# Differential attention over two sets of three score banks, with the division moved to the drain

## The diff under test

The scores of a unit now fill three banks without a gap: those of the first softmax bank 0 and half of bank 1, those of the second the other half of bank 1 and bank 2. There are two such sets, used in turn. The four score matmuls alternate between the softmaxes, and a semaphore holds back the second write into the shared bank. TensorE's order is now: first four pieces of unit u turned, values of u-1, last two pieces of u turned (through the same bank 6), scores of u+2. VectorE's order is: maxima of u+1, then weighing of u. The weighing is one pass, first exponential plus ratio times the second, with the ratio from `lam` and both sums; the division by the first sum is done when a block of outputs leaves PSUM, and the squares and their sums are taken there, block by block. Both copies of turned weights are ScalarE's.

```diff
--- before.py
+++ after.py
@@ -1044,85 +1044,95 @@
     scale = 32 ** -0.5
     keys = S + 2 * P
     units = [(b, h) for b in range(TB) for h in range(4)]
+    pr, wT = (x[:].rearrange("p k n -> p (k n)")[:, 0:n * keys].rearrange("p (u i n) -> p u i n", u=2, n=keys)
+              for x, n in ((core.free, 4), (core.hT, 2)))
     with stage(core, "diff") as s:
-        free = core.free[:].rearrange("p k n -> p (k n)")
-        pr, wt = (free[:, 2 * i * keys:2 * (i + 1) * keys].rearrange("p (a n) -> p a n", a=2) for i in range(2))
-        wT = s.sb("weights_turned", [P, 2, keys])
         o = s.sb("out", [P, TB * 4, 64])
         sq = s.sb("squares", [P, TB * 4, 64])
         ss, rt, ri = (s.sb(x, [P, TB * 4]) for x in ("sum_squares", "root", "inverse_root"))
-        mx, nm, den, rd, lr = (s.sb(x, [P, 2, 2]) for x in ("max", "neg_max", "sums", "inverse", "scaled_inverse"))
-        scored, maxed, exped, weighed, turned, copied_a, copied_v, pved, chain_v, drained, meaned, rooted = (
-            s.sem(x) for x in ("scored", "maxed", "exped", "weighed", "turned", "copied_a", "copied_v", "pved", "chain_v",
-                               "drained", "meaned", "rooted"))
+        mx, nm = (s.sb(x, [P, 2, 2]) for x in ("max", "neg_max"))
+        den, rd, ratio = s.sb("sums", [P, 2, TB * 4]), s.sb("inverse", [P, 4]), s.sb("ratio", [P, 2, 2])
+        scored, maxed, exped, weighed, turned, copied, pved, chain_v, drained, meaned, rooted, shared = (
+            s.sem(x) for x in ("scored", "maxed", "exped", "weighed", "turned", "copied", "pved", "chain_v",
+                               "drained", "meaned", "rooted", "shared_bank"))
+
+        def scores(u):
+
+            return PS[:, 3 * (u % 2):3 * (u % 2) + 3, :].rearrange("p a n -> p (a n)")
 
         @s.block.tensor
         def _(pe):
             def score(u):
                 b, h = units[u]
-                for i in range(2):
+                if u >= 2:
+                    pe.wait_ge(exped, 2 * (u - 1))
+                at = 3 * (u % 2)
+                for i, bank, c0, k0, n in ((0, 1, 0, S, 2 * P), (1, 2, 0, 2 * P, S), (0, 0, 0, 0, S), (1, 1, 2 * P, 0, 2 * P)):
+                    part = slice(64 * (h % 2) + 32 * i, 64 * (h % 2) + 32 * i + 32)
+                    if i and bank == 1:
+                        pe.wait_ge(shared, u + 1)
+                    mm = nc.tensor.matmul(PS[:, at + bank, c0:c0 + n], qT[part, h // 2, b * P:(b + 1) * P], kT[part, h // 2, k0:k0 + n],
+                                          start=True, stop=True, tile_position=(64 * (h % 2) + 32 * i, 0))
+                    if not i and bank == 1:
+                        mm.then_inc(shared, 1)
+                mm.then_inc(scored, 1)
+
+            def turn_weights(u, n0, n1):
+                if n0:
+                    pe.wait_ge(copied, 2 * u + 1)
+                else:
+                    pe.wait_ge(weighed, u + 1)
                     if u:
-                        pe.wait_ge(exped, 2 * (u - 1) + i + 1)
-                    part = slice(64 * (h % 2) + 32 * i, 64 * (h % 2) + 32 * i + 32)
-                    q = qT[part, h // 2, b * P:(b + 1) * P]
-                    pos = (64 * (h % 2) + 32 * i, 0)
-                    nc.tensor.matmul(PS[:, 2 * i, :], q, kT[part, h // 2, 0:S], start=True, stop=True, tile_position=pos)
-                    nc.tensor.matmul(PS[:, 2 * i + 1, 0:2 * P], q, kT[part, h // 2, S:keys], start=True, stop=True,
-                                     tile_position=pos).then_inc(scored, 1)
-
-            def turn_weights(u):
-                pe.wait_ge(weighed, u + 1)
-                if u >= 1:
-                    pe.wait_ge(copied_a, u)
-                    pe.wait_ge(copied_v, u)
-                for i in range(6):
-                    mm = nc.tensor.transpose(PS[:, 4 + i // 4, (i % 4) * P:(i % 4 + 1) * P],
-                                             wt[:, u % 2, i * P:(i + 1) * P], core.ident)
+                        pe.wait_ge(copied, 2 * u)
+                for n in range(n0, n1):
+                    mm = nc.tensor.transpose(PS[:, 6, (n - n0) * P:(n - n0 + 1) * P], pr[:, u % 2, 0, n * P:(n + 1) * P], core.ident)
                 mm.then_inc(turned, 1)
 
             def values(u):
                 b, h = units[u]
-                pe.wait_ge(copied_a, u + 1)
-                pe.wait_ge(copied_v, u + 1)
-                if h == 0 and b >= 2:
-                    pe.wait_ge(drained, b - 1)
+                pe.wait_ge(copied, 2 * u + 2)
+                if h == 0 and b:
+                    pe.wait_ge(drained, b)
                 for i in range(6):
                     if i < TB:
                         val = proj[:, i, OFF["cv"] + 64 * h:OFF["cv"] + 64 * h + 64]
                     else:
                         val = projc[:, i - TB, 512 + 64 * h:512 + 64 * h + 64]
-                    mm = nc.tensor.matmul(PS[:, 6 + b % 2, 64 * h:64 * h + 64], wT[:, u % 2, i * P:(i + 1) * P], val,
+                    mm = nc.tensor.matmul(PS[:, 7, 64 * h:64 * h + 64], wT[:, u % 2, 0, i * P:(i + 1) * P], val,
                                           start=i == 0, stop=i == 5)
                 mm.then_inc(pved, 1)
 
             score(0)
+            score(1)
+            for u in range(len(units)):
+                turn_weights(u, 0, 4)
+                if u:
+                    values(u - 1)
+                turn_weights(u, 4, 6)
+                if u + 2 < len(units):
+                    score(u + 2)
+            values(len(units) - 1)
+
+        @s.block.scalar
+        def _(act):
+            def exps(u):
+                act.wait_ge(maxed, u + 1)
+                if u >= 2:
+                    act.wait_ge(turned, 2 * (u - 1))
+                for i in range(2):
+                    nc.scalar.activation(pr[:, u % 2, i, :], scores(u)[:, i * keys:(i + 1) * keys], ACT.Exp, bias=nm[:, u % 2, i:i + 1],
+                                         scale=scale, accum_out=den[:, i, u:u + 1]).then_inc(exped, 1)
+
+            exps(0)
             for u in range(len(units)):
                 if u + 1 < len(units):
-                    score(u + 1)
-                turn_weights(u)
-                if u:
-                    values(u - 1)
-            values(len(units) - 1)
-
-        @s.block.scalar
-        def _(act):
-            def copy(u):
-                act.wait_ge(turned, u + 1)
+                    exps(u + 1)
+                act.wait_ge(turned, 2 * u + 1)
                 if u >= 2:
                     act.wait_ge(pved, u - 1)
-                nc.scalar.copy(wT[:, u % 2, 0:4 * P], PS[:, 4, :]).then_inc(copied_a, 1)
-
-            for u in range(len(units)):
-                act.wait_ge(maxed, u + 1)
-                if u:
-                    act.wait_ge(weighed, u)
-                for i in range(2):
-                    flat = PS[:, 2 * i:2 * i + 2, :].rearrange("p a n -> p (a n)")[:, 0:keys]
-                    nc.scalar.activation(pr[:, i, :], flat, ACT.Exp, bias=nm[:, u % 2, i:i + 1], scale=scale,
-                                         accum_out=den[:, u % 2, i:i + 1]).then_inc(exped, 1)
-                if u:
-                    copy(u - 1)
-            copy(len(units) - 1)
+                nc.scalar.copy(wT[:, u % 2, 0, 0:4 * P], PS[:, 6, :]).then_inc(copied, 1)
+                act.wait_ge(turned, 2 * u + 2)
+                nc.scalar.copy(wT[:, u % 2, 0, 4 * P:keys], PS[:, 6, 0:2 * P]).then_inc(copied, 1)
             act.wait_ge(meaned, 1)
             nc.scalar.activation(rt[:], ss[:], ACT.Sqrt).then_inc(rooted, 1)
 
@@ -1130,39 +1140,40 @@
         def _(v):
             link = Chain(v, chain_v)
 
-            def copy(u):
-                v.wait_ge(turned, u + 1)
+            def top(u):
+                v.wait_ge(scored, u + 1)
+                link(nc.vector.tensor_reduce(mx[:, u % 2, :], scores(u).rearrange("p (i n) -> p i n", i=2), AX.X, ALU.max))
                 if u >= 2:
-                    v.wait_ge(pved, u - 1)
-                nc.vector.tensor_copy(wT[:, u % 2, 4 * P:keys], PS[:, 5, 0:2 * P]).then_inc(copied_v, 1)
+                    v.wait_ge(exped, 2 * (u - 1))
+                nc.vector.tensor_scalar(nm[:, u % 2, :], mx[:, u % 2, :], -scale, None, ALU.mult).then_inc(maxed, 1)
+
+            def weigh(u):
+                v.wait_ge(exped, 2 * (u + 1))
+                link(nc.vector.reciprocal(ratio[:, u % 2, 0:1], den[:, 1, u:u + 1]))
+                link(nc.vector.scalar_tensor_tensor(ratio[:, u % 2, 1:2], ratio[:, u % 2, 0:1], lam[:, 0:1], den[:, 0, u:u + 1],
+                                                    ALU.mult, ALU.mult))
+                nc.vector.scalar_tensor_tensor(pr[:, u % 2, 0, :], pr[:, u % 2, 1, :], ratio[:, u % 2, 1:2], pr[:, u % 2, 0, :],
+                                               ALU.mult, ALU.add).then_inc(weighed, 1)
 
             def drain(b):
+                link(nc.vector.reciprocal(rd[:], den[:, 0, 4 * b:4 * b + 4]))
                 v.wait_ge(pved, 4 * (b + 1))
```

(46 more changed lines are left out.)

## What the kernel has to compute

```python
def _diff_core(q1, q2, k1, k2, v, lam):
    scale = C_DQ ** -0.5
    p1 = jax.nn.softmax(jnp.einsum('bqhd,bkhd->bhqk', q1, k1).astype(jnp.float32) * scale, axis=-1)
    p2 = jax.nn.softmax(jnp.einsum('bqhd,bkhd->bhqk', q2, k2).astype(jnp.float32) * scale, axis=-1)
    w = p1 - lam * p2
    return jnp.einsum('bhqk,bkhe->bqhe', w.astype(v.dtype), v)

def diff_attn(q1, q2, k1, k2, v, lam):
    Bn, Lq, H, dq = q1.shape
    nb = Lq // BLK
    qb1 = q1.reshape(Bn, nb, BLK, H, dq).swapaxes(0, 1)
    qb2 = q2.reshape(Bn, nb, BLK, H, dq).swapaxes(0, 1)
    out = lax.map(lambda qs: _diff_core(qs[0], qs[1], k1, k2, v, lam), (qb1, qb2))
    return out.swapaxes(0, 1).reshape(Bn, Lq, H, v.shape[-1])

def diff_out(o, gsub, lam_init):
    Bn, L, H, dv = o.shape
    return (rmsnorm(o, gsub) * (1.0 - lam_init)).reshape(Bn, L, H * dv)
```

## The kernel as it stood

| what | us |
|---|---|
| median of three runs (lowest, highest) | 3244.61 (3244.48, 3246.24) |
| the profiled execution's own time | 3246.29 |
| its span in the trace | 3244.4 |
| first score matmul of the stage | 369.34 |
| last copy of an output block out of PSUM begins | 486.83 |
| first matmul of the stage behind it | 493.75 |
| in between: squares of all outputs (128x1024), their sums | 1.23, 1.22 |

### Profiler output for the unedited kernel

The page is one execution under the profiler, slowest core; times in us unless marked ns, Lnnn a source line. Parts: engine busy times, 40 slices in busy tenths (PEclk is TensorE's granted clock), DMA queues, the critical chain, the costliest instruction groups (busy, mean ns, idle before and its releaser), DMA issues. The chain is left out here.

```text
span 3244.4 us, 30792 instructions
## 1 busy us (share of the span) xinstructions
PE 2604.3 (80%) x11817; PEld 2134.0 (66%) x11817; DVE 1517.8 (47%) x1922; ACT 1131.5 (35%) x1423; POOL 213.3 (7%) x208
## 2 busy tenths in 40 slices
PE   3665996849997587896777998979886687889988
PEld 1554773647776465675666887867776566668877
DVE  4317554448886435544333554212366442355522
ACT  3212333117775322433323442132333143144421
POOL 0002000010000000000000000031154000000000
PEclk7886757859999795788898999989866788989999
DMA  4224104259998220003202332222200041033322
GB/s 158 77 62 153 62 1 168 65 195 349 392 392 299 102 95 1 1 14 118 94 14 66 104 91 91 78 78 91 81 1 2 26 147 51 13 96 100 92 84 85
DMA packets 249319, 339.88 MB, mean 105 GB/s; under 512 B 14304, under 2 KB 125672, under 8 KB 249192
## 3 DMA queue, kind: packets, MB, share of 16 engines
q1 hardware_dynamic: 242208, 315.27, 28.8%
q10 hardware_dynamic: 4680, 14.49, 1.2%
q0 software_dynamic: 2304, 8.39, 0.7%
HBM read 305.60 MB, written 32.51 MB: 104 GB/s over the span
## 5 line engine op out<-in xcount | busy, mean ns | idle before, releaser
L147 DVE TENSOR_TENSOR weight_slots_rounded<-weight_slots,weight_slots_rounded 128x2048 fp32r<-128x2048 f32 (+1 forms) x155 | 347.7, 2250 | 757.7 <-ACT weight_slots_rounded L137 757.7
L137 ACT CAST weight_slots_rounded<-weight_slots 128x2048 fp32r<-128x2048 f32 (+1 forms) x170 | 317.5, 1875 | 813.9 <-DMA weight_slots<-in_ffn_w_down 179.4
L383 PE MATMUL psum<-weight_slots_rounded,features_high_rounded 128*128 128x512 f32 (+1 forms) x1600 | 494.2, 391 | 46.2 <-PEq L192 35.2
L2166 PE MATMUL psum<-features_high_rounded,weight_slots_rounded 128*128 128x512 f32 x1408 | 437.8, 392 | 1.5 <-PEq L192 1.5
L383 PEld LDWEIGHTS psum<-weight_slots_rounded,features_high_rounded 128*128 128x128 f32 x1600 | 303.3, 192 | 109.7 <-issue 48.3
L383 PE MATMUL psum<-weight_slots_rounded,features_low_rounded 128*128 128x512 f32 (+1 forms) x800 | 312.1, 390 | 0.0
L2166 PEld LDWEIGHTS psum<-features_high_rounded,weight_slots_rounded 128*128 128x128 f32 x1408 | 266.9, 190 | 57.8 <-issue 2.0
L2166 PE MATMUL psum<-features_low_rounded,weight_slots_rounded 128*128 128x512 f32 x704 | 275.9, 392 | 0.0
L1445 DVE TENSOR_TENSOR weight_slots_rounded<-weight_slots,experts_weights_high 128x2048 fp32r<-128x2048 f32 x102 | 232.3, 2290 | 53.9 <-ACT experts_weights_high L1378 53.0
L383 PE MATMUL psum<-weight_slots_rounded,ffn_hidden_high 128*128 128x512 f32 x704 | 219.7, 393 | 19.3 <-PEq L192 19.3
L1378 ACT CAST experts_weights_high<-weight_slots 128x2048 fp32r<-128x2048 f32 x102 | 194.1, 1906 | 84.5 <-DMA weight_slots<-in_w_gate 24.6
(11 more groups left out here) (568 smaller groups left out, 4220.4 us busy)
## 6 DMA issues: line engine op xcount, KB each, us to landing
weight_slots<-in_ffn_w_up SPq DMA_DIRECT2D x88, 512.0 KB, 5.1
weight_slots<-in_w_gate SPq DMA_DIRECT2D x34, 1024.0 KB, 9.8
weight_slots<-in_w_up SPq DMA_DIRECT2D x34, 1024.0 KB, 9.8
weight_slots<-in_w_down SPq DMA_DIRECT2D x34, 1024.0 KB, 8.7
weight_slots<-in_w_ada SPq DMA_DIRECT2D x24, 1024.0 KB, 5.2
weight_slots<-in_ffn_w_down SPq DMA_DIRECT2D x20, 1024.0 KB, 5.0
weight_slots<-in_xa_w_kv SPq DMA_DIRECT2D x16, 1024.0 KB, 5.1
weight_slots<-in_hgrn_w_in SPq DMA_DIRECT2D x16, 1024.0 KB, 5.2
```

The source lines that it names most:

```text
L137: self.nc.scalar.copy(self.hi(n, shape), self.raw(n, shape)).then_inc(self.rounded, 1)
L147: eng.tensor_tensor(self.lo(n, shape), self.raw(n, shape), self.hi(n, shape).bitcast(F32), ALU.subtract).then_inc(self.split, 1)
L383: mm = nc.tensor.matmul(core.PS[:, 4 * half + b, 0:cols], a, wt, start=k == 0 and i == 0, stop=k == last_k and i == 2)
L2166: mm = nc.tensor.matmul(bank(m, g), wt, a[:, k, :], start=k == 0 and x == 0, stop=k == KT - 1 and x == 2)
```

## On the chip

The kernel now needs 1.4% more time.

| | before | after |
|---|---|---|
| median (lowest to highest), us | 3244.73 (3244.48 to 3246.24) | 3290.69 (3289.46 to 3292.22) |
| span of the profiled execution, us | 3244.4 | 3290.0 |
| first score matmul of the stage | 369.37 | 370.14 |
| first matmul of the stage behind it | 493.79 | 537.57 |
| the stage, by difference | 124.4 | 167.4 |

The ratio of the times is 1.0141, with a 95% interval of 1.0123 to 1.0158: the changed kernel is slower by 46 us. The stage itself is 43.0 us longer. Of the rest of the 45.6 us between the two spans, 0.8 lies ahead of the stage and 1.8 behind it, where the two kernels do the same work. The two rows of starts are those of the matmuls; the weight loads ahead of them start 0.03 or 0.04 us earlier.

The account below looks back on a forecast made before the run. TensorE was taken to set the pace, now waiting for VectorE's maxima and weighing in each unit. Gap +48, start and last unit about -3, tail about -1.6, alternating scores -1 give +42 us: 3287 us, range 3274 to 3296.

Parts of the forecast that it names:

- TensorE sets the pace before the change, so VectorE's saved pass and copy are worth nothing: Middle of the stage: TensorE busy 20.00 of 20.00 us, 6.89 us a unit; VectorE's saved pass and copy were hidden.
- The new order leaves a gap of 3.4 us per unit: Between scores of u+1 and turning of u: maxima 1.76 us, small operations, weighing 1.02; a unit becomes 10.3 us.
- Fourteen units pay it, +48 us: Over the stage: fourteen units each pay the gap of about 3.4 us, adding 48 us.
- About 3 us come back at the start and in the last unit, and 1.6 in the tail: Stage ends: early second scores and no last weighing wait, about -3 us; three blocks' squares leave the tail, about -1.6.
- The alternating score matmuls save 1 us: TensorE's scores: alternating matmuls between the softmaxes may overlap better, put at -1 us.
- The copies on ScalarE and the single turning bank: Turning of the weights: the forecast sum held no term for these copies or the one bank.
- The way to the other side, a full granted clock: TensorE in the stage: full clock makes its work about 3.5 us a unit, kernel about 3240 us; no separate chance given.

## Looking back

### Why the kernel became slower, and how the prediction stood

**The main cause** is VectorE's new order: it takes the maxima of unit u+1 ahead of the weighing of unit u. TensorE turns the weights of u right after the scores of u+1. So VectorE cannot weigh before those scores are complete, and TensorE has nothing to do while VectorE takes the maxima and weighs. In the trace TensorE waits 3.43 to 3.50 us for the weighing in nearly every unit, and a unit takes 10.29 or 10.36 us instead of 6.88. In one unit near the end it waits 3.87 us and the unit takes 10.72; no run tells why. With this order alone turned round, the kernel took 3259.12 us instead of 3290.69, and the stage 137.5 us instead of 167.4. With ScalarE's first copy moved ahead of the exponentials as well, it took 3242.09 us against 3247.79 of the kernel before beside it (ratio 0.9987, 0.9974 to 1.0000), and the stage 118.9 us against 124.4. ScalarE's order alone changed nothing (168.1 us of stage, in one run).

The loss, by the starts of TensorE's turnings in the two traces (a drain is the copy of a block of outputs out of PSUM):

| stretch of the stage | before, us | after, us | difference |
|---|---|---|---|
| first scores to turning of unit 0 | 8.39 | 7.03 | -1.36 |
| unit 0 to unit 1 | 6.88 | 8.77 | +1.89 |
| units 1 to 14, 13 steps | 89.46 | 134.36 | +44.90 |
| unit 14 to the last drain | 12.73 | 11.91 | -0.82 |
| last drain to the next stage | 6.96 | 5.36 | -1.60 |
| sum | 124.42 | 167.43 | +43.01 |

The forecast was 3287 us, within 3274 to 3296; the kernel took 3290.69. Its steps stood as follows.

- **TensorE sets the pace before the change, so VectorE's saved pass and copy are worth nothing.** Held. TensorE was busy for 20.00 of 20.00 us. With both orders put right, and the pass and the copy still saved, the unit was only 0.10 us shorter (6.78 against 6.88). In the changed kernel, though, the weighing lies in TensorE's gap. A second pass, 0.62 us in the trace before, would there have made each unit longer by about as much, some 9 us in fourteen units; this is an estimate from that row, and no run tests it.
- **The new order leaves a gap of 3.4 us per unit, made of the maxima, three small operations and one weighing pass.** Held: 3.43 to 3.50 us in the trace from unit 1 to unit 13. From the start of the maxima (434.08) to the turning (437.47) it is 3.39 us. That the maxima are inside the gap was shown apart from the rest: when they were taken twice, the gap grew to 5.23 us and the stage by 28.2 us, 16 times 1.76.
- **Fourteen units pay it, +48 us.** Held. The thirteen steps from unit 1 to unit 14 grew by 44.90 us, 3.45 each, and fourteen of that size are 48.4 us. The alternating scores, below, are already in this number.
- **About 3 us come back at the start and in the last unit, and 1.6 in the tail.** The tail was exact, 6.96 to 5.36 us, since only a quarter of the squares and sums is left behind the last drain. The ends gave back 1.36 and 0.82 us. The step from unit 0 to unit 1 grew by 1.89 us where the others grew by 3.45; that is another 1.56. No values of a unit before stand in that step, and it went from the turning to the next scores in 2.40 us (377.17 to 379.57) instead of 3.93 (427.11 to 431.04). In all 3.7 us came back against the 3 forecast.
- **The alternating score matmuls save 1 us.** About held in size, but no run changes them alone. From the first score matmul of a unit to the start of its maxima it was 3.06 or 3.07 us before (429.86 to 432.93). After the change it was 2.97 or 2.98 in eleven of fourteen units, 3.04 in two and 3.41 in the last. That is some 0.7 us less over the fourteen. With both orders put right, where TensorE waits for nothing, scores to turning took 2.86 us (427.30 to 430.16) against 2.96 before. One of the eleven, in the changed kernel:

```profile
389.86 2.93 PE L1074 MATMUL psum<-c_k,c_q 32*128 32x256 f32 x8
...
392.84 1.76 DVE L1145 TENSOR_REDUCE diff_max<-psum 128x2 f32<-128x1536 f32 x1 [6.96 <-PE psum L1074]
```

- **The copies on ScalarE and the single turning bank.** The sum gave them no cost, and in the changed kernel they had none. But their cost was only covered: with VectorE's order put right, the copy queued behind the exponentials held TensorE for 0.95 us in each unit, and the unit took 8.00 us instead of 6.78.
- **The way to the other side, a full granted clock.** It did not come: 0.50 in the middle of the stage in every kernel, with TensorE busy for 13.06 us of 20.00 or for all 20.00. With the maxima taken twice it was busy for 9.54 of 20.00, and the clock was 0.50 as well.

The measured time is 3.7 us above the predicted one. The stage accounts for 1.0 of that (43.0 against 42); of the rest, 2.6 us is in spans of the trace outside the stage. The kernel before by itself spread from 3243.82 to 3252.94 us in 14 runs, so I read no cause into it.

The Trainium skill's page "Perfetto Trace Analysis", section Optimization Strategy, says to find the gaps on the engine that is being optimised and what it waits for there, and that a gap which repeats can mean too few buffers for the next tile. The first part is how this case is read. The second is not what the runs show here: the repeating gap of 3.43 to 3.50 us came with two sets of score banks in place of one, and went with the same buffers and another order.

### What to carry to other kernels

When a pipeline gets one more stage of run-ahead, write down the order of each engine's queue and ask of each item whether it waits for something later than the item behind it needs. Here one swap on an engine that was idle for most of the stage cost 30 us, because the item that was wanted at once stood behind one whose input was not there yet. After that cure, look again: the next wait (0.95 us on the copy) could not be seen while the first one covered it, and its cure took the stage from 137.5 to 118.9 us.

### What the runs showed of the hardware

TensorE's granted clock stayed at 0.50, the lower level of 1.2 GHz, through some 90 us in which the profile has it busy without a break, both in the kernel before (385 to 475 us) and with both orders put right (383 to 473 us). The stage begins at the full level. In the trace after the change, the clock was 1.00 in the stretch of the first scores and 0.50 from 377 us on, and it fell within a wait of 4.67 us for the first unit's weighing:

```profile
369.00:372.00 3.00, 1.88 (x16) 1.59 (x16) 0.95 (x2) 0.00 (x0) 0.00 (x0) 1.00 0.00 0
372.00:377.00 5.00, 0.49 (x3) 0.09 (x1) 4.78 (x7) 3.27 (x7) 0.00 (x0) 0.86 0.00 0
377.00:380.00 3.00, 2.16 (x8) 1.43 (x10) 0.11 (x1) 1.37 (x4) 0.00 (x0) 0.50 0.00 0
```

But the fall does not need that wait. With VectorE weighing first, the clock fell during the first scores, in a stretch where TensorE was busy for 2.00 of 2.00 us:

```profile
369.00:371.00 2.00, 2.00 (x13) 1.67 (x15) 0.24 (x1) 0.00 (x0) 0.00 (x0) 0.81 0.00 0
371.00:374.00 3.00, 1.17 (x5) 0.43 (x2) 1.68 (x2) 1.25 (x3) 0.00 (x0) 0.50 0.00 0
```

The Trainium skill's page "TensorE: Matmul & The Clock Gate", Part 1, says that the lower level is the default and that activity releases it. The fall within the wait agrees with that. The fall in a busy stretch does not, and neither do the 90 us without a return, if activity is the busy time that the profile shows. No run here tells what of these matmuls (32 rows in the scores, 64 columns in the values, float32) keeps the clock down.
